# Scores of four query heads in one matmul over one key partition half, in a hybrid attention layer on eight cores

## What was changed

A quad now holds four heads of the same parity that share a key head: qd = 2g + par takes heads 8g + par, 8g + par + 2, + 4 and + 6. All four lie in the same partition half and in neighbouring chunks of `fTq`. So one matmul with the keys of that half as weights takes 4 x 128 = 512 columns, and a quad has two matmuls (one for each key block), each of which fills one PSUM bank. The tile is ordered key block, head, query. The mask is applied in one instruction with 1024 elements (512 in block 0). pv reads the same tiles in the new order. The sinks, and the gate and output of GpSimd's product, are read and written with a stride: four runs of 64 channels with 64 between them.

```diff
-            S5 = ps67[:].rearrange("p (par kb j q) -> p par kb j q", par=2, kb=2, j=2)
+            S4 = ps67[:].rearrange("p (kb j q) -> p kb j q", kb=2, j=4)
+            pv = p_sb[u][:].rearrange("p a b c q -> p (a b c q)").rearrange("p (kb j q) -> p kb j q", kb=2, j=4)
...
-                    for j in range(2):
-                        for par in range(2):
-                            h = h0 + 2 * j + par
-                            c = h // 2
-                            lo = par * 64
-                            last = e.matmul(S5[:, par, kb, j, :], lhsT=kT2[ksl][lo:lo + 64, g, :], rhs=fTq[sl][lo:lo + 64, c, :],
-                                            start=True, stop=True)
+                    last = e.matmul(S4[:, kb, :, :], lhsT=kT2[ksl][lo:lo + 64, g, :], rhs=fTq[sl][lo:lo + 64, g * 4:(g + 1) * 4, :],
+                                    start=True, stop=True)
...
-                P.op("scalar", lambda e: e.activation(out=p_sb[u][:], in_=S5, func=AF.Exp, scale=0.125),
+                P.op("scalar", lambda e: e.activation(out=pv, in_=S4, func=AF.Exp, scale=0.125),
                      reads=[R_ps6, R_ps7], writes=[R_psb[u]])
-
-                def fn(e):
-                    last = None
-                    for par in range(2):
-                        last = e.tensor_tensor(out=p_sb[u][:, par, :, :, :], in0=p_sb[u][:, par, :, :, :],
-                                               in1=mask2[:].unsqueeze(2).to_broadcast([128, 2, 2, 128]), op=ALU.mult)
-                    return last
-                P.op("vector", fn, reads=[R_psb[u]] + CONSTS, writes=[R_psb[u]])
+                P.op("vector", lambda e: e.tensor_tensor(out=pv, in0=pv,
+                                                         in1=mask2[:].unsqueeze(2).to_broadcast([128, 2, 4, 128]), op=ALU.mult),
+                     reads=[R_psb[u]] + CONSTS, writes=[R_psb[u]])
...
-                for j in range(2):
-                    for par in range(2):
-                        for jj, kb in enumerate(kbs):
-                            ksl = n % 3 if kb == 1 else (n - 1) % 3
-                            last = e.matmul(O4[:, 2 * j + par, :], lhsT=p_sb[u][:, par, kb, j, :], rhs=vaug[ksl][:, g, 0:65],
-                                            start=(jj == 0), stop=(jj == len(kbs) - 1))
+                for j in range(4):
+                    for jj, kb in enumerate(kbs):
+                        ksl = n % 3 if kb == 1 else (n - 1) % 3
+                        last = e.matmul(O4[:, j, :], lhsT=pv[:, kb, j, :], rhs=vaug[ksl][:, g, 0:65],
+                                        start=(jj == 0), stop=(jj == len(kbs) - 1))
...
-            P.op("vector", lambda e: e.tensor_tensor(out=small[:, 8:12], in0=O4[:, :, 64], in1=sinkexp[:, qd * 4:qd * 4 + 4], op=ALU.add),
+            skx = sinkexp[:].rearrange("p (g j t) -> p g j t", g=2, t=2)[:, g, :, par]
+            P.op("vector", lambda e: e.tensor_tensor(out=small[:, 8:12], in0=O4[:, :, 64], in1=skx, op=ALU.add),
...
-            P.op("gpsimd", lambda e: e.tensor_tensor(out=OA[sl][:, qd * 256:(qd + 1) * 256], in0=OGT[:, u, :],
-                                                     in1=SG[sl][:, qd * 256:(qd + 1) * 256], op=ALU.mult),
+            oav = OA[sl][:].rearrange("p (g j t d) -> p g j t d", g=2, t=2, d=64)[:, g, :, par, :]
+            sgv = SG[sl][:].rearrange("p (g j t d) -> p g j t d", g=2, t=2, d=64)[:, g, :, par, :]
+            P.op("gpsimd", lambda e: e.tensor_tensor(out=oav, in0=ogt, in1=sgv, op=ALU.mult),
```

More of the change, by code:

```diff
@@ L534, in a_scores @@
             g = qd // 2
+            par = qd % 2
             u = qd % 2
-            h0 = qd * 4
+            lo = par * 64
             kbs = [1] if n == 0 else [0, 1]
-            S5 = ps67[:].rearrange("p (par kb j q) -> p par kb j q", par=2, kb=2, j=2)
+            S4 = ps67[:].rearrange("p (kb j q) -> p kb j q", kb=2, j=4)
+            pv = p_sb[u][:].rearrange("p a b c q -> p (a b c q)").rearrange("p (kb j q) -> p kb j q", kb=2, j=4)
             def fn(e):
@@ L553, in a_scores @@
             if n == 0:
-                P.op("scalar", lambda e: e.activation(out=p_sb[u][:, :, 1, :, :], in_=S5[:, :, 1, :, :], func=AF.Exp, scale=0.125),
+                P.op("scalar", lambda e: e.activation(out=pv[:, 1, :, :], in_=S4[:, 1, :, :], func=AF.Exp, scale=0.125),
                      reads=[R_ps6, R_ps7], writes=[R_psb[u]])
-                def fn(e):
-                    last = None
-                    for par in range(2):
-                        last = e.tensor_tensor(out=p_sb[u][:, par, 1, :, :], in0=p_sb[u][:, par, 1, :, :],
-                                               in1=mask2[:, 1, :].unsqueeze(1).to_broadcast([128, 2, 128]), op=ALU.mult)
-                    return last
-                P.op("vector", fn, reads=[R_psb[u]] + CONSTS, writes=[R_psb[u]])
+                P.op("vector", lambda e: e.tensor_tensor(out=pv[:, 1, :, :], in0=pv[:, 1, :, :],
+                                                         in1=mask2[:, 1, :].unsqueeze(1).to_broadcast([128, 4, 128]), op=ALU.mult),
+                     reads=[R_psb[u]] + CONSTS, writes=[R_psb[u]])
             else:
-                P.op("scalar", lambda e: e.activation(out=p_sb[u][:], in_=S5, func=AF.Exp, scale=0.125),
+                P.op("scalar", lambda e: e.activation(out=pv, in_=S4, func=AF.Exp, scale=0.125),
                      reads=[R_ps6, R_ps7], writes=[R_psb[u]])
-                def fn(e):
-                    last = None
-                    for par in range(2):
-                        last = e.tensor_tensor(out=p_sb[u][:, par, :, :, :], in0=p_sb[u][:, par, :, :, :],
-                                               in1=mask2[:].unsqueeze(2).to_broadcast([128, 2, 2, 128]), op=ALU.mult)
-                    return last
-                P.op("vector", fn, reads=[R_psb[u]] + CONSTS, writes=[R_psb[u]])
+                P.op("vector", lambda e: e.tensor_tensor(out=pv, in0=pv,
+                                                         in1=mask2[:].unsqueeze(2).to_broadcast([128, 2, 4, 128]), op=ALU.mult),
+                     reads=[R_psb[u]] + CONSTS, writes=[R_psb[u]])
         def a_pv(n, qd):
```

## The computation

```
h = rms_norm(x);  proj = h @ w_in          # 1024 x 7440
q, k = rope(a_q), rope(a_k)                # 16 query heads, 2 key heads, 64 channels
o_a = sliding_window_attention(q, k, v, sinks) * silu(a_gate);  y_a = o_a @ w_a
o_b = rms_norm(gated_linear_attention(...)) * silu(b_gate);     y_b = o_b @ w_b
x = x + (sigmoid(m_a) * y_a + sigmoid(m_b) * y_b) @ w_out;  return rms_norm(x)
```

```
s = q . k / 8 over 2 x 128 keys, masked;  p = softmax([s, sink])[..., :-1];  o = p @ v
```

## Where the time went without the edit

| | |
|---|---|
| median of 3 runs | 921.3 us (919.09 to 1020.39) |
| profiled execution | 920.9 us, its slowest core's span 919.5 us |
| spans of the 8 cores | 908.9 to 919.5 us |
| TensorE busy in the span | 787.6 us (86%) |
| VectorE busy | 443.4 us (48%) |
| ScalarE busy | 374.8 us (41%) |
| GpSimd busy | 269.5 us (29%) |
| mean granted clock of TensorE, core 0 | 0.948 |

### Its profile

The page is one execution under the profiler, slowest core; times in us unless marked ns, Lnnn a source line. Parts: engine busy times, 40 slices in busy tenths (PEclk is TensorE's granted clock), DMA queues, the critical chain, the costliest instruction groups (busy, mean ns, idle before and its releaser), DMA issues.

```text
span 919.5 us, 13829 instructions; the slowest of 8 cores (908.9 to 919.5 us)
## 1 busy us (share of the span) xinstructions
PE 787.6 (86%) x4952; PEld 404.4 (44%) x4952; DVE 443.4 (48%) x725; ACT 374.8 (41%) x588; POOL 269.5 (29%) x211
## 2 busy tenths in 40 slices
PE   0159999999988999999699969999997999999793
PEld 0124544445444444444345534544443454544341
DVE  1250047777763445544423456677772444444244
ACT  3532334443343445444346433434442434434253
POOL 5010012323322445555410022222221454555200
PEclk9975589999999999999999989999997999999998
DMA  9999500720099506504954430000070200002045
GB/s 195 246 158 214 179 1 2 126 82 1 1 150 140 101 24 231 182 24 88 292 216 161 160 138 1 1 2 1 5 270 2 92 1 1 1 1 92 24 161 183
DMA packets 24837, 90.77 MB, mean 99 GB/s; under 512 B 3121, under 2 KB 4273, under 8 KB 20930
## 3 DMA queue, kind: packets, MB, share of 16 engines
q1 hardware_dynamic: 12114, 68.36, 21.6%
q0 software_dynamic: 12656, 21.53, 15.9%
HBM read 82.05 MB, written 29.36 MB: 121 GB/s over the span
## 4 chain that ended last, share of the span: by engine, by line
PE 60%; DVE 11%; issue 9%; DMA 9%; ACT 6%; POOL 3%; SPq 0%; DVEq 0%; ACTq 0%; POOLq 0%
PE bigB L376 21%; PE bigA L376 21%; PE tp L385 3%; DMA fs<-x 3%; DMA ws<-w_in 3%; PE ps L865 3%; PE ps L852 2%; PE pk L874 2%; DVE p_sb L571 2%; DVE oa L726 2%; DMA ws<-w_b 2%; ACT fTo L392 1%; ACT fs L501 1%; PE tp L376 1%; PE pk L589 1%
## 5 line engine op out<-in xcount | busy, mean ns | idle before, releaser
L376 PE MATMUL bigB<-ws,hT 128*128 128x512 bf16 x896 | 210.8, 390 | 0.6 <-DMA ws<-w_in 0.4
L376 PE MATMUL bigA<-ws,hT 128*128 128x512 bf16 x896 | 207.1, 385 | 0.0
L376 PEld LDWEIGHTS bigB<-ws,hT 128*128 128x128 bf16 x896 | 87.0, 100 | 101.8 <-issue 11.8
L376 PEld LDWEIGHTS bigA<-ws,hT 128*128 128x128 bf16 x896 | 86.2, 99 | 98.0 <-issue 5.7
L468 POOL TENSOR_TENSOR hs<-fs 128x1024 bf16<-128x1024 f32 x16 | 37.6, 2348 | 238.6 <-DVE small L593 132.9
L601 POOL TENSOR_TENSOR oa<-ogt,sg 128x256 bf16<-128x256 f32 x64 | 45.4, 710 | 173.8 <-DVE ogt L598 173.7
L571 DVE TENSOR_TENSOR p_sb<-p_sb,mask 128x512 bf16<-128x512 bf16 x120 | 89.7, 788 | 12.9 <-ACT p_sb L565 12.9
L565 ACT ACTIVATE p_sb<-ps 128x1024 bf16<-128x1024 f32 x60 | 61.4, 1024 | 82.5 <-PE ps L549 74.3
L385 PE MATMUL tp<-ident,hs 128*128 128x128 bf16 x320 | 28.6, 242 | 49.1 <-ACT hT L392 24.6
L376 PE MATMUL bigA<-ws,fTo 128*128 128x512 bf16 x272 | 64.7, 393 | 6.0 <-ACT tm L740 2.2
L376 PE MATMUL bigB<-ws,fTo 128*128 128x512 bf16 x240 | 54.2, 379 | 3.9 <-DVE fs L659 1.9
(11 more groups left out here) (167 smaller groups left out, 1097.7 us busy)
## 6 DMA issues: line engine op xcount, KB each, us to landing
fs<-x SPq DMA_DIRECT2D x32, 512.0 KB, 4.2
ws<-w_in POOLq DMA_DIRECT2D x14, 1024.0 KB, 25.5
out<-fs SPq DMA_DIRECT2D x16, 512.0 KB, 2.6
ws<-w_a POOLq DMA_DIRECT2D x2, 1024.0 KB, 83.7
wscr_q<-ws SPq DMA_DIRECT2D x1, 2048.0 KB, 14.8
wscr_ga<-ws SPq DMA_DIRECT2D x1, 2048.0 KB, 15.0
wscr_ma<-ws SPq DMA_DIRECT2D x1, 2048.0 KB, 14.5
wscr_wa<-ws SPq DMA_DIRECT2D x1, 2048.0 KB, 7.0
```

The lines of the kernel that those rows point to most:

```text
L376: last = e.matmul(ps_tile[:, j0:j0 + w_], lhsT=lhs[:, c, lhs_sel], rhs=Wt[:, c, wcol0 + j0:wcol0 + j0 + w_], start=(c == 0), stop=(c == 7))
```

## Measured

New time over old: 0.9972, so close to no change.

The changed kernel took 919.26 us (median of 42 runs), the kernel before 921.61 us beside it. The ratio is 0.9972, with a 95% interval from 0.9962 to 0.9982: 2.6 us less. The forecast was 0.8 us less and a time of 920.5 us, so it has the side and the range, and is a third of the gain. In either kernel some executions are in a slower state, up to 1032.7 us, and the ratio is that of the others.

The account below looks back on a forecast made before the run. TensorE's order of work was taken to set the time. Terms by block, +0.2 - 0.5 + 0.37 - 0.38 - 0.6 + 0.07, gave -0.8 us and a forecast of 920.5 us, range 914.5 to 928.5.

Parts of the forecast that it names:

- Score matmuls dearer: TensorE's score groups: +0.21 us each at full clock, +0.43 at the lower clock, 0.54 us to the next start.
- Rival 3: Score groups: the second weight load is not hidden, +3.0 us over the kernel, 923.5 us; chance 0.12.
- Mask shorter: VectorE: one undivided 1024-element mask takes 0.67 us where a pair took 1.24 to 2.78; pv(3)'s stall goes.
- Rival 2: Undivided mask takes 1.24 us or lets GpSimd's product in, so gives nothing; +6.5 us, 927.8 us; chance 0.13.
- The longer mask holds up the key rotation and the q transposes by 0.16 us: After mask(1), GpSimd's product ends later, delaying the key rotation on VectorE and TensorE's q transposes by 0.16 us.
- rival 1: Product not later, or key rotation does not wait for it: 2.2 us more gain, 918.3 us; chance 0.17.
- Sum of a middle block: Attention's middle blocks: +0.21 for scores(0), +0.16 to the q transposes, -0.47 to pv(3); in all -0.10 us.
- Rival 5: GpSimd's product slower with runs of 64 elements, at twice 0.67 us; +6 us on the forecast, 926.5; chance 0.04.
- The total: Whole kernel: 0.8 us less, with a forecast median of 920.5 us; this forecast had chance 0.43.
- the ends: Blocks at the ends of each half: block 0 +0.2, block 6 +0.37, block 8 -0.38, block 15 +0.07 us.
- rival 4: Shorter waits in blocks 8 and 15 keep TensorE at 2.4 GHz: some -4 us, 916.5 us; chance 0.08.
- Blocks 6 and 7 lost to the weight transfer: Block 6 +0.37 us up to its gate projection; later gain until block 7's end lost waiting for gate weights.

Follow-up runs that it names:

- experiment 2: Changed kernel with the mask again in two instructions, so the matmul part alone; ratio to the kernel before 1.0076, 20.50 us a block.
- experiment 3: Changed kernel with a separate buffer for the rotation of the keys; ratio to the kernel before 0.997, 19.81 us a block.
- experiment 1: Kernel before with the mask part alone: tile reordered, mask in one instruction, matmuls as before; ratio to the kernel before 0.9934, 19.70 us a block.
- experiment 7: Reruns on one chip, ratios to the kernel before: changed kernel 0.9953, with separate key-rotation buffer 0.9944, mask part alone with that buffer 0.9898.
- experiment 4: Kernel before with the undivided mask and a separate key-rotation buffer, matmuls as before; ratio to the kernel before 0.9866, 911.24 us.
- experiment 6: Control: kernel before with only the separate buffer for the rotation of the keys; ratio to the kernel before 1.0013, 20.17 us a block.
- experiment 5: Kernel of experiment 4 with the last output projection ahead of B's first gate projection, first half only; ratio to the kernel before 0.9867.

## Looking back

### Why the prediction was right, and where it was not

**Score matmuls dearer: right.** Predicted 0.54 us for a group, measured 0.54 (0.43 + 0.11). Rival 3, the second weight load standing open, would have made it 0.64.

**Mask shorter: right.** 0.68 for 0.67, and GpSimd's product does not get in between. Rival 2 was built as experiment 2, and its price of +0.41 us a block and about 6.5 us in all was measured as +0.40 and a ratio of 1.0076 (7 us).

**The longer mask holds up the key rotation and the q transposes by 0.16 us: right.** 0.16 measured, and rival 1 falls with experiment 3, which gives it the 0.19 us that it would have had.

**Sum of a middle block: right.** -0.10 predicted, 20.10 to 20.00 measured. The sum is small because +0.21, +0.16 and -0.47 nearly cancel. By the experiments the mask part alone is worth -0.40 us a block, and the matmul part +0.40 alone and +0.30 on top of it.

**Rival 5, the strided product: wrong,** by experiments 1 and 2.

**The total: too small, -0.8 against -2.6 (-1.7 to -3.5).** The terms that were mis-sized are those for the ends. In medians of the eight cores, forecast and measured: block 0 +0.2 and +0.07, blocks 1 to 5 -0.5 and -0.31, blocks 6 and 7 +0.37 and -0.25, block 8 -0.38 and -0.39, blocks 9 to 14 -0.6 and -0.94, block 15 +0.07 and +0.26. I took blocks 1 and 14 for middle blocks. Their pv(3) waited longer for the mask before (0.68 and 0.86 us in their rows, where the earlier trace rows has 0.51), so that they lose 0.27 and 0.45 us, where I had 0.10 each. Against this, blocks 2 to 5 gain only 0.04 for 0.40, on which more below. Attention is 1.6 us shorter in the medians in this way.

Medians of stretches do not add up to a median of the whole, though; averages over the eight cores do. In the two profiled executions attention is 2.8 us shorter by them, 0.7 of it from block 15 to B, and the rest of the kernel adds nothing (1.1 us less behind attention, 1.1 more before its first scores). Both places go by the clock. First the end of block 15. The granted clock in the window of the earlier trace rows, in the changed kernel:

```profile
690.00:700.00 10.00, 8.09 (x55) 3.75 (x53) 4.01 (x9) 2.99 (x4) 1.59 (x2) 0.83 0.00 2
```

0.83 on this core where core 0 had 0.68 before. The stretch from block 15 to B took 31.6 us on three cores of the kernel before, the slowest three, 28.3 on two and 27.0 on the other three; in the changed kernel it took 28.6 on seven and 26.9 on one, and again 28.6 on all eight in experiment 7. That is rival 4 in part: it had the place, a chance of 0.08 and a price of 4 us, and the slowest cores of the kernel before gained 3 of them here.

The other place is one that no part of the prediction had: the last two blocks of stage B in the second half, where the two kernels are the same. First the kernel before, TensorE, with one stretch of time (engines' busy time, then clock, DMA share and GB/s); then the changed kernel:

```profile
866.00:872.00 6.00, 4.74 (x16) 1.81 (x16) 0.00 (x0) 1.94 (x2) 0.00 (x0) 0.72 0.01 3
865.41 0.61 PE L385 MATMUL tp<-ident,oa 128*128 128x128 bf16 x8 [2.96 <-DVE oa L726]
867.28 5.30 PE L376 MATMUL bigA<-ws,fTo 128*128 128x512 bf16 x16 [1.26 <-ACT fTo L392]
...
854.00:859.00 5.00, 4.37 (x17) 2.22 (x19) 0.33 (x2) 1.90 (x8) 2.40 (x2) 0.66 0.01 3
862.43 0.61 PE L385 MATMUL tp<-ident,oa 128*128 128x128 bf16 x8 [1.40 <-DVE oa L716]
864.30 3.61 PE L376 MATMUL bigA<-ws,fTo 128*128 128x512 bf16 x16 [1.26 <-ACT fTo L392]
```

In the changed kernel the low clock comes ahead of TensorE's wait for VectorE, and that wait shrinks from 2.96 us to 1.40: it swallows the loss. In the kernel before it comes behind the wait, over 16 matmuls that then take 5.30 us. From the start of the last but one product into `oa` (line 726) to that of the first sum of the last projection that follows (line 797) it is 30.7 to 31.0 us on all eight cores of the changed kernel, in both of its profiles, where the low clock comes early; so it is on two cores of the kernel before. On its other six, with the low clock late, or on one both early and late, it is 32.4 to 32.8. In the profiles of experiments 1 and 3 all cores have both, and 32.9 to 33.1 us. What decides where the clock falls is open. Nor is the gain only a matter of which core is the slowest: in the set of experiment 7 the average of all eight cores' spans fell from 917.2 us (20 executions) to 913.7 (11).

So the forecast's side stands on a mechanism that was right, and its size in the middle blocks too; that the whole came out as near as it did owes something to luck, for errors of 0.6 us in blocks 6 and 7 and of 0.3 in blocks 9 to 14 stand beside two of 0.2 the other way, in blocks 1 to 5 and in block 15, and what the clock did in these two places was not in the sum. The prediction also put 2% as about what a measurement can tell from no change; the interval of 0.1% each way told 0.28%.

**Blocks 6 and 7 lost to the weight transfer: not so in the changed kernel, half shown beyond it.** The forecast let the wait for the gate's weights take back what block 6 gains behind its gate projection, by the 0.41 us that core 0 waits. Block 6 became 0.27 us shorter, and from block 7 to B it was 27.04 us for 27.02. On five of the eight cores of the kernel before (1, 3, 5, 6 and 7) there was no such wait: the gate projection started 0.06 us after the last transpose had started. One core was read as if it were all. Experiments 4, 6 and 7 show the wait growing where the blocks get shorter by more; experiment 5, which was to take it away, put another in its place.

### What to carry to other kernels

When one instruction is split in two and another engine shares a resource with it, the other's instruction goes between the halves: the pair cost 1.24 us where one undivided instruction takes 0.68. Look for the split before the matmul count: four times fewer matmuls cost 0.21 us a group here, because the old ones ran two at a time in the halves of the array (in block 4 they start in pairs, 2 to 4 ns apart, a pair about every 0.06 us). And after making an instruction indivisible, look at who was served in its gap, and who reads or overwrites that one's buffers: that cost 0.16 of the 0.47 us gained, and a separate buffer brought 0.19 back.

### What the runs showed of the hardware

- Two score matmuls of 512 columns in the same half of the array, with different weights, take 0.54 us with all that stands around a group, as two full-height ones would. They start 0.226 us apart, where full-height ones start 0.215 apart, and the second load begins while the first matmul runs: it is hidden. The Trainium skill, "TensorE: Matmul & The Clock Gate", section "Part 3: Packing small matmuls — row/col tiling", has weight loads overlap running matmuls only where the row group differs, though it also names a background weight buffer that lets a load go ahead. Here the row group did not differ and the load was hidden all the same, so the first statement alone does not hold here, and the measurement decides.
- GpSimd's product took 0.67 us beside two short masks, 0.92 under one of 0.68 that had begun 0.28 before it, and 1.12 where it met the mask right after GpSimd's own addition. In both latter cases it ends 0.52 to 0.54 us after the mask, and the mask of 0.68 is no longer for the product beside it.
- In block 4 of the changed kernel the rotation of the keys started 0.46 us after the product and not 0.10 as in the blocks around it, on all eight cores, in both of its profiles and in that of experiment 1. So blocks 2 to 5 took 0.36 us more than four times 20.00. In experiment 1 they took 0.35 more than four times 19.70. With the separate buffer, where nothing waits there, nothing is lost. The row in the changed kernel:

```profile
212.76 0.29 DVE L482 TENSOR_TENSOR ogt<-tp,cos_t 128x128 f32<-128x128 f32 x1 [0.98 <-POOL oa L592]
```

Its cause stays open.
